# Rotary heads of two attention mixers: the rotated tile is kept in a PSUM bank and split from there by ScalarE and VectorE

**Trace summary.** One profiled execution on the slowest core, in us unless ns is written; L12 is line 12 of the kernel. 1 busy time (PEld: TensorE's weight loads), 2 busy tenths in 40 slices (PEclk: granted clock), 3 DMA queues, 4 the chain that ended last, 5 costly groups with the idle time before them and its releaser, 6 DMA issues.

```text
span 2530.7 us, 27249 instructions
## 1 busy us (share of the span) xinstructions
PE 2376.7 (94%) x10316; PEld 1866.8 (74%) x10316; DVE 1322.0 (52%) x2094; ACT 1052.2 (42%) x1687; POOL 625.5 (25%) x347
## 2 busy tenths in 40 slices
PE   5989998999999998997899999999899989999998
PEld 3657776778888886675677888887566667888886
DVE  3667365244444444666646454456466646444455
ACT  4444267433323343444445333234345554323234
POOL 5332344540000054332331000014544440000022
PEclk8989999999999999998999999999899999999999
DMA  4111222333323332111012333322211112333231
GB/s 135 42 34 51 84 75 72 104 100 103 97 88 109 100 99 67 43 62 33 26 48 73 110 96 100 97 92 68 83 51 51 59 43 84 107 93 99 92 100 67
DMA packets 56722, 198.29 MB, mean 78 GB/s; under 512 B 6417, under 2 KB 6929, under 8 KB 56593
## 3 DMA queue, kind: packets, MB, share of 16 engines
q1 hardware_dynamic: 55296, 194.28, 24.2%
q10 hardware_dynamic: 1296, 2.27, 0.2%
HBM read 194.43 MB, written 2.10 MB: 78 GB/s over the span
## 4 chain that ended last, share of the span: by engine, by line
PE 65%; DVE 17%; ACT 11%; issue 4%; POOL 3%; DMA 0%; DVEq 0%; ACTq 0%; POOLq 0%
PE bank L1226 21%; PE bank L1227 20%; PE bank L1228 20%; DVE stats_sb L1755 2%; POOL w_lo L1890 2%; ACT w_hi L1371 2%; DVE pt_lo L1578 1%; DVE t_tiles L1744 1%; DVE t_tiles L1764 1%; PE bank L1232 1%; ACT t_tiles L1421 1%; ACT pt_hi L1396 1%; POOL m_tiles L1932 1%; DVE t_tiles L1634 1%; PE bank L1276 1%
## 5 line engine op out<-in xcount | busy, mean ns | idle before, releaser
L1226 PE MATMUL bank<-a_hi,w_hi 128*128 128x512 f32 x1512 | 617.8, 409 | 45.9 <-POOL a_lo L1919 17.4
L1227 PE MATMUL bank<-a_lo,w_hi 128*128 128x512 f32 x1512 | 596.5, 395 | 0.0
L1228 PE MATMUL bank<-a_hi,w_lo 128*128 128x512 f32 x1512 | 596.5, 395 | 0.0
L1226 PE MATMUL bank<-h_hi,w_hi 128*128 128x512 f32 x1296 | 520.7, 402 | 20.7 <-DVE v_lo L1578 5.8
L1890 POOL TENSOR_TENSOR w_lo<-w_raw,w_hi 128x1024 fp32r<-128x1024 f32 x163 | 392.6, 2413 | 539.1 <-ACT w_hi L1371 484.0
L1228 PE MATMUL bank<-h_hi,w_lo 128*128 128x512 f32 x1296 | 508.6, 392 | 0.0
L1227 PE MATMUL bank<-h_lo,w_hi 128*128 128x512 f32 x1296 | 508.5, 392 | 0.0
L1371 ACT ACTIVATE w_hi<-w_raw 128x1024 fp32r<-128x1024 f32 x339 | 355.2, 1051 | 320.5 <-PE bank L1228 303.1
L1226 PEld LDWEIGHTS bank<-a_hi,w_hi 128*128 128x128 f32 x1512 | 288.8, 191 | 124.9 <-issue 38.2
L1559 DVE TENSOR_TENSOR w_lo<-w_raw,w_hi 128x1024 fp32r<-128x1024 f32 x196 | 243.6, 1245 | 240.9 <-ACT w_hi L1371 240.9
L1228 PEld LDWEIGHTS bank<-a_hi,w_lo 128*128 128x128 f32 x1512 | 288.1, 191 | 62.3
(11 more groups left out here) (294 smaller groups left out, 2701.6 us busy)
## 6 DMA issues: line engine op xcount, KB each, us to landing
w_raw<-in_weights SPq DMA_DIRECT2D x359, 512.0 KB, 3.5
x_resid<-in_x ACTq DMA_DIRECT2D x8, 256.0 KB, 9.5
out<-x_resid SPq DMA_DIRECT2D x8, 256.0 KB, 2.0
m_tiles<-in_p SPq DMA_DIRECT2D x6, 256.0 KB, 4.0
mats<-in_mats SPq DMA_DIRECT2D x1, 320.0 KB, 8.3
cos_sb<-in_rope SPq DMA_DIRECT2D x1, 256.0 KB, 9.0
sin_sb<-in_rope SPq DMA_DIRECT2D x1, 256.0 KB, 9.8
t_tiles<-in_positions SPq DMA_DIRECT2D x1, 256.0 KB, 3.7
```

The costliest lines, as they stand in the source:

```text
L1226: pe.matmul(out, w_parts[0], x_parts[0], start=start, stop=False)
L1227: pe.matmul(out, w_parts[0], x_parts[1], start=False, stop=False)
L1228: return pe.matmul(out, w_parts[1], x_parts[0], start=False, stop=stop)
```

**Old kernel.**

- time, median of 3 runs: 2530.75 us (2527.24 to 2534.07)
- profiled execution: time, span: 2531.96 us, 2530.7 us
- TensorE busy: 2376.7 us (94%)
- VectorE, ScalarE, GpSimd busy: 1322.0, 1052.2, 625.5 us (52%, 42%, 25%)
- granted TensorE clock, mean: 0.977
- rotations of the mixture: 8, between 987 and 1101 us
- rotations of the differential heads: 16, between 1796 and 2019 us
- TensorE's waits for VectorE's sine product: mixture, differential heads: 0.8 us; 2.4 + 2.2 + 0.8 us

**Task.**

```python
def apply_rope(x, cos, sin, rot):
    x1, x2, rest = x[..., :half], x[..., half:rot], x[..., rot:]
    return jnp.concatenate([x1 * c - x2 * s, x2 * c + x1 * s, rest], axis=-1)

# mixture
h = x @ w_in
qa = apply_rope(h[..., :o1].reshape(shape_a), cos_a, sin_a, A_ROT)
ka = apply_rope(h[..., o1:o2].reshape(shape_a), cos_a, sin_a, A_ROT)
va = h[..., o2:o3].reshape(shape_a)
out_a = dilated_mixture(qa, ka, va)
...
# differential heads
h = x @ w_qkv
q = apply_rope(h[..., :C_QK].reshape(B, S, C_HEADS, 2, C_HEAD_DIM), cos_c, sin_c, C_ROT)
k = apply_rope(h[..., C_QK:2 * C_QK].reshape(B, S, C_HEADS, 2, C_HEAD_DIM), cos_c, sin_c, C_ROT)
v = h[..., 2 * C_QK:].reshape(B, S, C_HEADS, 2 * C_HEAD_DIM)
s = jnp.einsum("bhcqd,bhckd->bhcqk", qi, kf) * (dh ** -0.5)
a = jax.nn.softmax(s, axis=-1)
o = jnp.einsum("bhqk,bhkd->bhqd", a[:, :, 0] - lam * a[:, :, 1], vf)
```

**Modification.** In the mixture and the differential heads the rotation takes its bank from 5 and 6 instead of 0 and 1, and both the sine product and the sum are written to that bank. ScalarE rounds from the bank, VectorE (before: GpSimd) makes the remainder from the bank, and the bank is given back after the remainder. No second scratch tile is used; the tile of the cosine product comes from a ring of three tiles in the mixture, one for each unit. The first block's rotations keep their scratch tile and GpSimd's remainder; their sine product too is now written to the bank in place and the sum read from it, and their bank is given back after the sum.

```diff
-    def rotate(key, src, src_after, dst_op, dst_i, dst_home, dst_free, matrix, s0, s1, first_bank=(0, 2)):
-        b, before = p.bank(*first_bank, ("rot_sin", *key))
-        p.add("rotate", *key, bank=b, buf=(src, s0, s1), before=src_after, before_bank=before,
-              before_tmp=p.take(s0, ("rot_add", *key)) + p.take(s1, ("hi", dst_op, dst_i), ("lo", dst_op, dst_i)),
-              arg=(matrix, dst_op, dst_i))
+    def rotate(key, src, src_after, dst_op, dst_i, dst_home, dst_free, matrix, s0, s1=None, first_bank=(0, 2)):
+
+        b, before = p.bank(*first_bank, ("rot_add", *key) if s1 else ("lo", dst_op, dst_i))
+        done = p.take(s1, ("hi", dst_op, dst_i), ("lo", dst_op, dst_i)) if s1 else ()
+        p.add("rotate", *key, bank=b, buf=(src, s0, s1 or ("bank", b)), before=src_after, before_bank=before,
+              before_tmp=p.take(s0, ("rot_add", *key)) + done, arg=(matrix, dst_op, dst_i))
         p.free[src] = (("swapped", *key), ("rot_cos", *key))
-        p.split(dst_op, dst_i, dst_home, s1, (("rot_add", *key),), dst_free)
+        p.split(dst_op, dst_i, dst_home, s1 or ("bank", b), (("rot_add", *key),), dst_free, lo="pool" if s1 else "dve")
...
-    def qkv_of(prefix, n, op, src, dst, dst_free, values, s0, s1):
+    def qkv_of(prefix, n, op, src, dst, dst_free, values, s0):
...
-                    "swap_rot", s0, s1()))
+                    "swap_rot", s0, None, (5, 7)))
...
-        yield from qkv_of("ab_", u, "ab", a, qk[2 * (u % 2):2 * (u % 2) + 2], (("scores", 2 * u + 1, 3),), m[6 + u % 2], m[2],
-                          lambda: p.next_of("rot1", m[3:5]))
+        yield from qkv_of("ab_", u, "ab", a, qk[2 * (u % 2):2 * (u % 2) + 2], (("scores", 2 * u + 1, 3),), m[6 + u % 2], p.next_of("rot0", m[2:5]))
...
-        yield from qkv_of("c_", hh, "c", h, qk[2 * (hh % 2):2 * (hh % 2) + 2], (("scores", ("c", hh, 1), 3),), m[2], m[3], lambda: ("rstd", 0))
+        yield from qkv_of("c_", hh, "c", h, qk[2 * (hh % 2):2 * (hh % 2) + 2], (("scores", ("c", hh, 1), 3),), m[2], m[3])
...
-                dve.tensor_tensor(ap(s1), bank, sin_t, ALU.mult).then_inc(*up("dve_value", "rot_sin", *s.key))
+                dve.tensor_tensor(bank, bank, sin_t, ALU.mult).then_inc(*up("dve_value", "rot_sin", *s.key))
                 q.wait_ge(("rot_sin", *s.key), ("rot_cos", *s.key))
-                dve.tensor_tensor(ap(s1), ap(s1), ap(s0), ALU.add).then_inc(*up("dve_value", "rot_add", *s.key))
+                dve.tensor_tensor(ap(s1), bank, ap(s0), ALU.add).then_inc(*up("dve_value", "rot_add", *s.key))
```

**Outcome.** Run time went up by 1.2%.

The changed kernel takes 2562.27 us (median; 2557.52 to 2564.24) against 2531.3 us before: ratio 1.0124, interval 1.0111 to 1.0138. It is 31 us slower, outside the forecast range.

What follows compares the result with a forecast made beforehand. The prediction took TensorE to bound the kernel, busy 29.1 of 31 us in a typical differential-heads slot. Its terms, 6.2 - 1 - 2 - 0.5, gave about 2.7 us saved, hence 2528 us, range 2519 to 2536.

Steps and rivals of the forecast that it cites:

- On balance VectorE is about as late as before: VectorE, 24 rotations: 16.5 us added work and some 0.6 us rounding wait each, against shrinking 24.8 us cosine-product waits.
- 2 us at the value split: VectorE's queue: 16 remainders ahead of the value split delay it 0.1 to 0.2 us each, adding about 2 us.
- about 3.5 us: Banks 5 and 6: held longer, about 3.5 us, for the rotation, the rounding and the remainder.
- 1 us of cost: Banks 5 and 6: some eight uses of two banks in 31 us leave room, so the longer hold costs 1 us.
- The saving of 6.2 us on banks 0 and 1: Differential heads and mixture: TensorE's 6.2 us of waits behind the sine product should mostly go.
- The clock: Whole kernel: slightly more than the 0.1% saving if the clock holds better; no separate size given.
- The way to the other side: VectorE's in-order wait for ScalarE meets a 1.05 us weight rounding each rotation, delaying the softmax: about 2544 us, chance 0.12.

**Why the prediction was wrong.**

**The main cause.** The remainder was put into VectorE's queue, which works in a fixed order. The remainder needs ScalarE's rounded part, so VectorE now stands still behind every one of the 24 sums until ScalarE has rounded (0.7 us each, 17.6 us in all after the change), and then works another 0.69 us. With only the remainder moved to VectorE and the banks as before, the kernel took 2547.04 us against 2529.03, which is 18 us of the 31. Of its two parts, an added operation of the same length that waits for no other engine cost 5.3 us, and the wait with an operation of one column 11.1 us. The rest came from the banks: taking the rotations' bank from 5 and 6 cost 10 us by itself and 6 on top of the moved remainder, and the sum in the bank with the hold up to the remainder about 6 more. With the whole change but in banks 0 and 1 the kernel took 2559.28 us, so with the long hold the choice of banks mattered little.

**"On balance VectorE is about as late as before": the step that failed.** The forecast set VectorE's added work and wait off against its idle time for GpSimd's cosine product (24.8 us in the differential heads), which was to shrink as GpSimd lost the remainders. It hardly did: 22.9 us after. The traces show why. In GpSimd's queue a weight remainder of 2.4 us stands ahead of the cosine product, and it starts only when ScalarE has rounded those weights. At 1883 us of the trace after, GpSimd had been idle for 9.8 us when it began the weight remainder (1883.17); the cosine product ran from 1885.51, and VectorE, idle for 3.0 us, added it at 1886.91. Seven of the eight waits that make up the 22.9 us have this form, and seven of the nine before the change. GpSimd was waiting, not overloaded: before its weight remainders it idled 99.8 us in the differential heads before, and 164.7 after. (The view puts 31.8 of these down to VectorE's reductions, but the kernel's line waits only for the weights and ScalarE's rounding.) The 31 us taken from GpSimd became idle time.

**The forecast gave VectorE's lateness no price beyond 2 us at the value split.** VectorE was busy 142.6 of 229.8 us in the differential heads, 62%. But its share of the softmax lies inside one chain: scores on TensorE, reduction on VectorE, exponential on ScalarE, normalisation on VectorE, turn on TensorE. What stands ahead of it in VectorE's queue can count even when the share of busy time is far from full. The 0.69 us of work counted for a third (5.3 of 16.6 us), and a wait of some 0.8 us for more than half (11.1 of 18.8 us).

**The banks: "about 3.5 us" of hold and 1 us of cost.** The length was added up from durations (swap, sine, sum, rounding, remainder). It left out the time in which the bank waits to be served. At 1893 us of the trace after it was held for 7.6 us, of which VectorE's softmax work ahead of the rotation took 3.8 us, from the swap's end at 1893.9 to 1897.66. Counting uses of two banks in 31 us gave the impression of room. TensorE runs in a fixed order, though, and its turn of the probabilities came 3.2 us after the swap had started, needing the bank that the rotation held. In the differential heads these turns waited 22.2 us, where the forecast counted 1. With only the banks changed, and given back right after the sine product, they still waited 9.4 us.

**The saving of 6.2 us on banks 0 and 1** was right in kind, since no projection waits for a sine product any more. It was small against what was lost elsewhere. TensorE's wait for the value split, for which 2 us were added, fell from 7.1 to 4.4 us.

**The clock** was mentioned only as a small gain. TensorE was idle from 1896.1 to 1900.6 us and then had a granted clock of 0.52, the 1.2 GHz level, for 5.4 us; matmuls that elsewhere take 0.39 us took 0.63. After the other four such waits the clock of the same length of time was 0.74, 0.56, 0.50 and 0.71. Over the differential heads the mean fell from 0.96 to 0.92, and TensorE's busy time rose by 7.7 us. The Trainium skill, page "TensorE: Matmul & The Clock Gate", section "HAM oscillation — how this bites in real kernels", describes this: a gap in TensorE's work throttles its clock, and the work behind the gap starts slow. By that rule a wait is paid twice, and the trace agrees with these numbers.

**The way to the other side was named rightly and priced too low.** The forecast's rival was the in-order wait for ScalarE, with 2544 us and a chance of 0.12. With the remainder alone moved the kernel took 2547 us. The rival needed no weight rounding of 1.05 us to meet each rotation: no wait for the rounding after the change was longer than 0.7 us, and these short ones (0.6 us of rounding and the handover) were enough. That its size came out near the forecast's is thus in part luck. What was missing in it were the banks.

**What stays open.** The effects are not separable exactly: in the differential heads of the traces, one execution each, the banks' place alone added 3.7 us, the remainder alone 8.4, and both 16.7. How VectorE's lateness reaches TensorE is argued from the order of the work, not traced: with the remainder alone moved, TensorE was idle 4.6 us more in the differential heads and 3.8 us more busy, and no single wait of its own grew by more than 3.0 us. Whether a remainder put later in VectorE's queue, when ScalarE has long finished, would save most of the 11 us was not tried. The other parts of the diff were not run alone. The first block's sum from the bank cost nothing that shows: the stretch up to the mixture took 980.9 us after and 983.6 before. The mixture's ring of three tiles lies inside the 6.2 us by which the mixture grew.

**What to carry to other kernels.**

Before you move a dependent operation from an idle engine to a busier one, ask what it waits for, and what stands behind it in the new queue. On GpSimd the wait for the rounded part (33.5 us in the differential heads) cost TensorE 1.6 us there; on VectorE, which carries the softmax, the same wait blocks everything behind it.

A bank's hold is the time from its first write to its release, queueing included, and is read from the timeline; the sum of the durations is only its lower bound. And taking work from an engine shortens the waits for it only when work is what makes it late: look first at what ends that engine's own idle time.

**What the runs showed of the hardware.**

- VectorE can be held up while GpSimd works. VectorE's normalisation (L1764) has a median of 0.49 us, but took 2.04 us at 1893.77, while GpSimd made a weight remainder from 1893.17 to 1895.52, and ended 0.3 us after that one; the longest of all is 2.6 us. A one-column operation (L1767) has a median of 0.16 us and took 1.04 us at 1895.92, beside GpSimd's cosine product. The Trainium skill, page "Trainium Architecture — The Big Picture", section "What this means for kernel authors", says that the two share a pair of SBUF ports by an exclusive lock, and the trace fits that. These two hold-ups are 2.4 of the 3.8 us by which VectorE reached that rotation late. They are no new cost of the change, though: the same two operations took 1.44 and 1.06 us in the same place before. Over the differential heads L1767 took 10.5 us before and 14.9 after, but another operation that is held up so (L1880) 9.1 and 5.1.
- Writing the sine product back into its bank and adding from the bank cost VectorE almost nothing for 128x512 float32: medians of 698 and 699 ns against 690 and 692 ns with SBUF.
